# The low parts of the first weight pair behind each later norm: on GpSimd in place of VectorE

## The edit

In the five norms with m > 0 the two subtractions that form `wlo` for the first pair of weight units (one in each slot) are issued on GpSimd. They wait for the same `whi` and signal the same `s_w`. All other `wlo` stay on VectorE. The operations that GpSimd had before, all in the token mixer, follow in the order of the phases.

```diff
@@ gpsimd
-            for l in range(DEPTH):
+            for i, (kind, l, m, hf, units, kt) in enumerate(phases):
+                if kind in ("in", "win") and hf == 0 and m > 0:
+                    for s in range(2):
+                        pool.wait_ge(s_whi[s], pair0(i) + 1)
+                        low(wlo[:, s, 0:kt], raw[:, s, 0:kt], whi[:, s, 0:kt]).then_inc(s_w[s], 1)
+                if kind != "win":
+                    continue
                 tq = TOK if l < DEPTH - 1 else SEQ
                 if l < DEPTH - 1:
                     pool.wait_ge(s_f2[l], 2)
@@ vector, norm(i, m)
                 scaled(0, 0)
                 scaled(0, 1)
                 low(0, 0)
-                if m:
-                    split_lo(i + 1, 0, 0)
                 scaled(0, 2)
                 low(0, 1)
                 if m:
                     sum_part(m, 1, 0)
                     add_part(i, 1, 1)
-                    split_lo(i + 1, 1, 0)
                     sum_part(m, 1, 1)
                 for k in range(2, KD):
                     if k + 1 < KD:
```

## What the kernel has to compute

```python
def rms_norm(x, w):
    xf = x.astype(jnp.float32)
    y = xf * lax.rsqrt(jnp.mean(xf * xf, axis=-1, keepdims=True) + NORM_EPS) * w.astype(jnp.float32)
    return y.astype(x.dtype)

def modulate(h, shift, scale):
    return h * (1.0 + scale) + shift

def swiglu(h, w_in, w_out):
    gate, up = jnp.split(h @ w_in, 2, axis=-1)
    return (jax.nn.silu(gate) * up) @ w_out

# in each layer
h = h + 0.5 * lm[2] * swiglu(modulate(rms_norm(h, norm_w[layer, 0]), lm[0], lm[1]), ffn_w_in[layer, 0], ffn_w_out[layer, 0])
...
y, yc = token_mix(modulate(rms_norm(h, norm_w[layer, 1]), lm[3], lm[4]), ...)
h = h + lm[5] * y
h = h + 0.5 * lm[8] * swiglu(modulate(rms_norm(h, norm_w[layer, 2]), lm[6], lm[7]), ffn_w_in[layer, 1], ffn_w_out[layer, 1])
```

## Baseline

| what | value |
|---|---|
| time, median of 3 runs | 2784.41 us (2782.95 to 2785.24) |
| time of the profiled execution | 2781.14 us |
| its span | 2779.0 us |
| PE (TensorE matmul) busy | 2692.2 us, 97% of the span |
| DVE (VectorE) busy | 1540.4 us, 55% |
| ACT (ScalarE) busy | 697.0 us, 25% |
| POOL (GpSimd) busy | 49.1 us, 2%, 51 instructions |
| mean granted TensorE clock | 0.987 |

### Its profile

One profiled execution on the slowest core, in us unless ns is written; L12 is line 12 of the kernel. 1 busy time (PEld: TensorE's weight loads), 2 busy tenths in 40 slices (PEclk: granted clock), 3 DMA queues, 4 the chain that ended last, 5 costly groups with the idle time before them and its releaser, 6 DMA issues.

```text
span 2779.0 us, 42188 instructions
## 1 busy us (share of the span) xinstructions
PE 2692.2 (97%) x15515; PEld 2331.0 (84%) x15515; DVE 1540.4 (55%) x2701; ACT 697.0 (25%) x1075; POOL 49.1 (2%) x51
## 2 busy tenths in 40 slices
PE   6999999999989999999999999999999989999998
PEld 4888888888879888888888888888887869888886
DVE  5776477543368377626773677257535466533332
ACT  4111111132247231111111311111113245422222
POOL 0000000000021000000000000000000020000000
PEclk9999999999989999999999999999999999999999
DMA  7877477413200167626762577257422300233332
GB/s 223 194 184 182 112 182 186 118 51 83 61 1 2 46 144 186 164 63 163 185 162 60 125 183 172 70 144 185 121 67 72 83 16 7 80 96 106 91 103 86
DMA packets 485789, 316.89 MB, mean 114 GB/s; under 512 B 30588, under 2 KB 483664, under 8 KB 485712
## 3 DMA queue, kind: packets, MB, share of 16 engines
q1 hardware_dynamic: 485712, 315.88, 44.5%
HBM read 313.73 MB, written 2.10 MB: 114 GB/s over the span
## 4 chain that ended last, share of the span: by engine, by line
PE 91%; DVE 4%; ACT 2%; issue 1%; DMA 1%; SPq 1%; DVEq 0%; ACTq 0%
PE pg L647 79%; PE pg L714 4%; PE p L951 2%; PE pn L935 1%; PE p L662 1%; DVE xlo L1480 1%; PE pg L894 1%; DVE tnorm L1472 1%; ACT whi L1043 0%; PE pg L899 0%; DMA ada_first<-in_w_ada 0%; DVE wlo L1332 0%; ACT qd L1148 0%; PE pg L900 0%; ACT xhi L1115 0%
## 5 line engine op out<-in xcount | busy, mean ns | idle before, releaser
L647 PE MATMUL pg<-xhi,whi 128*128 128x512 f32 x2880 | 801.9, 347 | 8.2 <-DVE wlo L1332 6.2
L647 PE MATMUL pg<-xlo,whi 128*128 128x512 f32 x2880 | 797.7, 345 | 0.0
L647 PE MATMUL pg<-xhi,wlo 128*128 128x512 f32 x2880 | 797.0, 345 | 0.0
L1043 ACT CAST whi<-raw 128x1024 fp32r<-128x1024 f32 (+1 forms) x288 | 321.7, 1118 | 1072.6 <-PE pg L647 1065.2
L1332 DVE TENSOR_TENSOR wlo<-raw,whi 128x1024 fp32r<-128x1024 f32 (+1 forms) x288 | 377.6, 1311 | 349.2 <-ACT whi L1043 346.3
L647 PEld LDWEIGHTS pg<-xhi,whi 128*128 128x128 f32 x2880 | 455.5, 188 | 77.8 <-DVE wlo L1332 7.7
L647 PEld LDWEIGHTS pg<-xhi,wlo 128*128 128x128 f32 x2880 | 456.1, 188 | 70.5
L647 PEld LDWEIGHTS pg<-xlo,whi 128*128 128x128 f32 x2880 | 455.6, 188 | 69.5
L1413 DVE SCALAR_TENSOR_TENSOR part<-ada,cond,part 128x256 f32<-128x256 f32 x960 | 465.3, 485 | 32.7
L1521 DVE SCALAR_TENSOR_TENSOR h<-pg,gcol,h 128x512 f32 (+1 forms) x118 | 71.4, 639 | 452.9 <-PE pg L647 452.9
L647 PE MATMUL pg<-ahi,whi 128*128 128x512 f32 x1100 | 305.9, 346 | 0.0
(11 more groups left out here) (202 smaller groups left out, 2017.3 us busy)
## 6 DMA issues: line engine op xcount, KB each, us to landing
ada<-in_w_ada SPq DMA_DIRECT2D x512, 256.0 KB, 4.1
raw<-in_ffn_w_in SPq DMA_DIRECT2D x176, 512.0 KB, 3.9
raw<-in_ffn_w_out SPq DMA_DIRECT2D x64, 704.0 KB, 4.5
raw<-in_w_in SPq DMA_DIRECT2D x24, 512.0 KB, 4.0
ada_first<-in_w_ada SPq DMA_DIRECT2D x8, 1024.0 KB, 12.0
raw<-in_w_in SPq DMA_DIRECT2D x16, 256.0 KB, 3.6
raw<-in_w_o SPq DMA_DIRECT2D x16, 256.0 KB, 2.7
raw<-in_w_o SPq DMA_DIRECT2D x32, 128.0 KB, 2.9
```

The source lines that it names most:

```text
L647: last = nc.tensor.matmul(pg[s][:, p0:p1], w[:, s, k], v[:, k, p0:p1], start=(k == 0 and n == 0), stop=(k == kt - 1 and n == 2))
L1043: nc.scalar.copy(whi[:, s, 0:nk], raw[:, s, 0:nk]).then_inc(s_whi[s], 1)
```

## Timing with the edit

New time over old: 1.0041, so close to no change.

The change made the kernel slower. Six runs each gave a median of 2796.3 us after (2789.74 to 2796.89) and 2784.82 us before (2782.95 to 2786.17); the ratio is 1.0041, with a 95% interval from 1.0031 to 1.0051, that is about 11.4 us.

The account below looks back on a forecast made before the run. The prediction took TensorE to bound the kernel, following VectorE's queue inside the five norms. Gains of 5 x 1.6 = 8 us plus perhaps 2 us from the clock gave 2784.4 - 10 = 2774 us, range 2768 to 2781 us.

Parts of the forecast that it names:

- The price of GpSimd's subtraction: On GpSimd in the five changed norms: estimated by columns at 2.5 us for 1024, from 1884 ns for 768.
- They leave that queue; nothing else does: In the five norms, two weight subtractions of 1.22 us leave VectorE's queue between the blocks, and nothing else leaves it.
- Block 1: In each changed norm, the first removed subtraction brings this block forward by about 1.1 us, which takes TensorE's wait there.
- The gain of 1.6 us foreseen for blocks 2 and 3: In each changed norm, the second removed subtraction adds only about 0.5 us, so these blocks come about 1.6 us earlier.
- TensorE's start: First block of the norm: slot 0's low part ready near 979.8 us, so TensorE still starts at 979.86 us.
- The path itself: TensorE bounds the kernel, but inside the five changed norms it follows VectorE's queue block by block.
- the clock: After the norms' waits: shorter waits may spare part of the stretch at granted clock 0.50, perhaps 2 us in all.
- The strongest way to the other side: GpSimd and VectorE disturb each other, GpSimd needs 4.5 us or more, TensorE starts 2 us later: about 2794 us; chance 0.07.

## Looking back

### Why the prediction was wrong

**The main cause.** GpSimd's subtraction and a VectorE instruction that reads two tensors in SBUF, the memory of the operands, do not run side by side. In each of the five norms two VectorE instructions that took 0.75 us (0.48 us in the last norm's shorter blocks) stood until GpSimd was done and took 2.28 to 2.84 us, 2.62 and 2.84 us in the norm of the first layer's second feed-forward; over the span the scaling operations took 19.7 us more, while the removed subtractions had taken 12.2 us. The measurement that shows it as the cause: a spare GpSimd subtraction that nobody reads, added to the kernel before at the same moments, made it 0.57% slower (0.41 to 0.74%), and four short memsets at each of those moments (1.65 us in all) changed nothing (ratio 0.9992, 0.9982 to 1.0002). The whole change cost 0.41% (0.31 to 0.51%). The Trainium skill states this rule in "SBUF — State Buffer", section "Who interferes with whom": a VectorE instruction with two SBUF inputs contends with a GpSimd instruction that reads SBUF, not with one that only writes it, and the one that issues second is blocked until the first is done. The subtractions and the memsets of these runs agree with it.

**The price of GpSimd's subtraction** was estimated at 2.5 us for 1024 columns, from 1884 ns for 768. It measured 2.57 us in the mean, so this term was right. It ran in 2.35 us where nothing was in its way.

**"They leave that queue; nothing else does"**, said of the two subtractions and VectorE's queue, is the step that failed. They left it, but the time of GpSimd came into it. Block 1, the second of the eight groups of 128 features that TensorE takes in turn, was to come 1.1 us earlier. Counted from ScalarE's first root of the norm, TensorE began it 6.21 us later before (981.18 - 974.97) and 9.04 us later after (988.42 - 979.38): 2.8 us later instead. The root and block 1 before, and the root after:

```profile
974.97 0.69 ACT L1106 ACTIVATE rstd<-pn,eps 128x512 f32<-128x512 f32 x1 [1.01 <-PE pn L708]
...
981.18 0.50 PE L714 MATMUL pg<-xhi,whi 128*128 128x512 f32 x1 [0.35 <-DVE xlo L1480]
```

```profile
979.38 0.69 ACT L1112 ACTIVATE rstd<-pn,eps 128x512 f32<-128x512 f32 x1 [1.01 <-PE pn L714]
```

The gain of 1.6 us foreseen for blocks 2 and 3 turned into a loss of 2.3 us (block 2 at 9.74 us before, 984.71 - 974.97, and at 12.01 us after, 991.39 - 979.38).

**TensorE's start** was to stay where it was. It came 0.8 us later (5.71 us behind the root against 4.89). GpSimd delivered slot 0's low part about when it was expected, by 4.97 us behind the root (984.35 - 979.38) against a foreseen 4.8; what came late was the first `xlo`, the low part of the scaled activations, which VectorE ended only 5.56 us behind the root (984.94 - 979.38), held by that same subtraction.

**The path itself** was read rightly: TensorE follows VectorE block by block in these norms, and what is taken from or put into that queue shows in the time. The five norms took 127.6 us in place of 118.0, where 108 was foreseen. Of these 9.6 us more TensorE was idle for 6.2 and busy for 3.4, with a mean granted clock of 0.84 to 0.87 against 0.86 to 0.93; the clock, which was to gain about 2 us from shorter waits, fell in four of the five norms as the waits grew.

**The strongest way to the other side** named a disturbance between the two engines and gave 2794 us, close to the measured 2796.3, but by luck, since it had the cost on the wrong engine: it had GpSimd slow down to 4.5 us, while GpSimd took 2.57 us in the mean and VectorE stood still. It was given 7 in 100 although the trace before could have priced it: in the token mixer one VectorE product of two SBUF tensors of 768 columns took 2.38 us under a GpSimd subtraction and the other of its shape 1.02 us without, while products with one operand in PSUM kept their 0.42 us under others. The prediction took GpSimd's price from those rows and did not look at what VectorE did meanwhile.

### What to carry to other kernels

Before work moves from VectorE to GpSimd, look at which VectorE instructions will run under it: if they read two SBUF tensors, as subtractions and scalings of SBUF data do, the time of GpSimd's instruction is added to VectorE's queue; here an instruction of 1.22 us was replaced by a hold of about 2 us. A single SBUF input is no safeguard: in the token mixer a cast from SBUF to SBUF took 1.71 us under GpSimd's subtraction and 0.56 us without. Where the trace before has both engines at work, compare the durations of one VectorE shape with and without GpSimd beside it; a hold shows there as a long busy time, not as an idle time. By these rows an offload of this kind should pay where VectorE is idle, or works from PSUM, for as long as GpSimd needs; no run here tried that.

### What the runs showed of the hardware

The hold is by whole instructions, and where both engines have more work queued they take turns: in the norm of the first layer's second feed-forward the second subtraction began at 984.35 us, VectorE's held instruction ended at 984.94, and the next one was held by the second subtraction, which ran until 987.16 us. It also works against GpSimd, whose 128x1024 subtraction took 2.35 us free and up to 2.8 us when a VectorE instruction was under way, as that second one did (2.81). What it does not touch are VectorE instructions with one operand in PSUM (0.42 us throughout 7.45 us of GpSimd's subtractions) and GpSimd memsets (0.37 us each, with VectorE's 0.75 and 1.22 us unchanged beside them). A VectorE cast with one SBUF input was held (1.71 us under a GpSimd subtraction in the token mixer, 0.56 without). A GpSimd instruction with a single SBUF input seems to take part as well, though no run was made for it: in the token mixer before the change a GpSimd copy of 64x256 took 0.65 us at 789.42 us beside a VectorE product of two SBUF tensors, against 0.40 us for most copies of this kind, and at 788.41 us such a product took 0.48 us, begun under a copy, against its usual 0.42.
